# GpSimd makes the lower parts of block two's weights in whole operations in place of quarters

## The chip, the cores and the metric

The kernel runs on one core of a Trainium2 chip. The core has five engines, each with its own instruction stream: TensorE (PE in the profile; PEld are its weight loads), VectorE (DVE), ScalarE (ACT), GpSimd (POOL) and SyncE (SP), which issues most of the transfers. They wait for each other by semaphores. Tiles of 128 partitions lie in SBUF; TensorE writes into PSUM (the tile `bank` in the profile). The metric is the device time of one execution in microseconds, as the median of several runs.

## What is computed

The input is 256 tokens of 1024 features, float32. The reference runs two blocks one after the other. Block one is a mixer of gated delta rules and pooling, then 16 experts that each take their best 32 tokens. Block two projects the tokens by `w_in`, mixes them by sparse attention and by a gated linear attention, projects by `w_out`, and ends with a gated feed-forward part:

```python
def second_block(x, norm_mix, w_in, w_gate_up, ..., norm_final):
    h = rmsnorm(x, norm_mix[l])
    proj = h @ w_in[l]
    (qa, ka, va, qi, ki, wi, qb, kb, vb, gdown, ogate) = jnp.split(proj, offsets, axis=-1)
    o_a = dsa_mixer(...)     # scores of qi, ki, wi choose topk keys for each query, then attention
    o_b = gla_mixer(...)     # chunked linear attention with gates
    ...
    x = x + jnp.concatenate([o_a, o_b], axis=-1) @ w_out[l]
    h = rmsnorm(x, norm_ffn[l])
    x = x + (jax.nn.silu(h @ w_ffn_gate[l]) * (h @ w_ffn_up[l])) @ w_ffn_down[l]
    return rmsnorm(x, norm_final)
```

In `dsa_mixer` the score of a query and a key is a sum over 8 heads of `relu(q.k)` times a weight of that head; the largest scores of a row are kept.

## The kernel before

**Weights in two parts.** The large products outside the experts are made in three products of a rounded type (fp32r): with each factor split into an upper part (the value rounded) and a lower part (what the rounding left), the kernel adds upper x upper, upper x lower and lower x upper (`three`, L1244). So each weight has to be split on the chip before TensorE can use it. Weights come in units: a unit is 128 partitions by 2048 columns (`UNIT`), 1 MB, loaded by SyncE into one of eight slots of the tile `ring`. The same memory, seen as the rounded type, is `slot_r`. ScalarE copies the unit into the upper half of the slot, which rounds it (`split_high`, L1193), and raises `w_hi`. Then the lower part is `value - rounded value`, written over the raw weights: `split_low`, L1218, on GpSimd and, for some units, the second half of the columns on VectorE. `unit_parts` makes TensorE wait for both.

**Which units are shared.** `dve_part(n)` says how many columns VectorE makes. In block two the units are numbered from `SECOND_FIRST`: unit 0 (by another helper, L1227, in quarters) and units 6 to 12 are made by GpSimd alone; of units 1 to 5, 13 to 16 and of all 33 units of the feed-forward part, GpSimd makes the first half and VectorE the second. Units 0 to 12 are columns of `w_in`, 13 to 16 those of `w_out`.

**What sets the order.** The order of each engine is written out by hand: `second_pe`, `second_act`, `second_pool` and `second_dve` for block two, `ff_pe` and so on for the feed-forward part. An engine starts its instructions in that order and waits where a semaphore says so. `second_pool` makes units 0 to 5, clears the state, makes unit 6, then three operations on the tiles of the linear attention (L1708 to L1710: `kdT`, `kbT` and `qbT` times their gates; the last raises `qin_ready`, for which TensorE's `gla_products` waits), then units 7 to 11, then the biases of the attention (L1722) with units 12 to 16 between them. `ff_pool` makes its 33 halves one after the other.

**VectorE's part around it.** `second_dve` makes its halves of units 2 to 5, then the gates (L1810 to L1821), then scores and choice for the two halves of the queries:

```python
def weigh(t, first):         # L1785: score = sum of relu * weight, 8 steps of 128x256 (t = 1) or 128x128 (t = 0)
    ...
            if i + j == 0:
                ins = dve.tensor_scalar(sc, r, w_, None, ALU.mult)                          # L1793
            else:
                ins = dve.scalar_tensor_tensor(sc, r, w_, sc, ALU.mult, ALU.add)            # L1795
```

It calls `weigh(1)`, `weigh(0)`, `choose(1)`, `choose(0)`; `choose` takes the largest eight scores and marks them, again and again (L1805, L1806), and makes the mask (L1807). Behind that come an evacuation of `qa` (L1774) and the triangle of the linear attention (L1832, two operations that raise `att_ready`); TensorE's first `gla_step` waits for it. In the feed-forward part VectorE's steps for one tile are L2113, L2122 and L2124, with ScalarE's L2073 and L2077 between them, and VectorE's halves (L1218) behind.

Of the kernel before, what the change touches and what calls it, by code (L numbers as in the profile page):

```python
# [47 lines left out]
F32 = mybir.dt.float32  # L48
F32R = mybir.dt.float32r
U32 = mybir.dt.uint32  # L50
ALU = mybir.AluOpType
# [91 lines left out]
def build(nc, io, out):  # L143
# [8 lines left out]
    with ctx:  # L152
        def sb(name, shape, dt=F32):
            return ctx.enter_context(nc.sbuf_tensor(name, shape, dt))
# [7 lines left out]
        with ExitStack() as slots:  # L162
            ring_r = [slots.enter_context(nc.sbuf_tensor(f"slot_r{s}", [P, SLOT], F32R)) for s in range(RING)]
        ring = sb("ring", [P, RING, SLOT])
# [418 lines left out]
        def mix1_pool(pool, link):  # L583
# [38 lines left out]
            for n in (2, 3):  # L622
                split_low(pool, N_FIRST + n, False)
# [530 lines left out]
        UNIT = SLOT // 2  # L1154
# [12 lines left out]
        def place(n):  # L1167

            if n < N_FIRST:
                return n % FB_SLOTS, landed(n % FB_SLOTS, "first", n // FB_SLOTS + 1)  # L1170
            if n < SECOND_FIRST:
                s = MIX1_SLOTS[n - N_FIRST]
                return s, landed(s, "mix1")
            m = n - SECOND_FIRST
            if m < N_SECOND:
                return m % SB_SLOTS, landed(m % SB_SLOTS, "second", m // SB_SLOTS + 1)
            m = n - FF_FIRST
            s = FF_SLOTS[m % RING]
            return s, landed(s, "ffn", m // RING + 1)
# [8 lines left out]
        QU = UNIT // 4  # L1188
# [13 lines left out]
        def split_count(n):  # L1202

            return n + 4

        def dve_part(n):

            m = n - SECOND_FIRST
            alone = m <= 0 or SB_SLOTS <= m < len(SECOND_COLS)
            return 0 if alone else UNIT // 2  # L1210

        def split_low(eng, n, on_dve):
            s, _ = place(n)
            start, end = (UNIT - dve_part(n), UNIT) if on_dve else (0, UNIT - dve_part(n))
            eng.wait_ge(S.w_hi, split_count(n))
            step = end - start if on_dve or n < SECOND_FIRST else QU
            for a in range(start, end, step):
                ins = eng.tensor_tensor(ring_r[s][:, a:a + step], ring[:, s, a:a + step], ring_r[s][:, a + UNIT:a + UNIT + step].bitcast(F32),  # L1218
                                        ALU.subtract)
            ins.then_inc(S.w_lo_dve if on_dve else S.w_lo_pool, 1)  # L1220

        def split_low_part(eng, n, i):
# [58 lines left out]
        SECOND_FIRST = N_FIRST + len(MIX1_SLOTS)  # L1281
# [407 lines left out]
        def second_pool(pool, link):  # L1689
# [11 lines left out]
            for n in range(1, 6):  # L1701
                split_low(pool, SECOND_FIRST + n, False)
            pool.wait_ge(S.proj2_out, 2)
            pool.memset(stateB, 0.0).then_inc(S.st_ready, 1)
            split_low(pool, SECOND_FIRST + 6, False)
            pool.wait_ge(S.gexp2_ready, 3)
            pool.wait_ge(S.rows2_evac, 4)
# [800 lines left out]
```

## Time and profile before

| what | us |
|---|---|
| median of 3 runs | 1473.89 |
| lowest and highest run | 1472.91, 1476.92 |
| profiled execution | 1473.17 |
| its span, from the first to the last instruction | 1471.4 |
| TensorE, VectorE, ScalarE, GpSimd busy | 1108.8, 350.6, 308.7, 310.0 |
| GpSimd: lower parts in quarters, L1218, 112 of 128x512 | 177.1 |
| GpSimd: lower parts in whole units, L1218, 11 of 128x2048, all in block one | 50.4 |

The page gives an engine's busy time as a sum over stages that have different limits. The stages here are block one's mixer (to some 200 us), the experts (to some 1105 us, filled by the transfers of their weights), block two's mixer (to some 1275 us) and the feed-forward part. A row of the timeline has a start, a busy time, the engine, the line, the operation with its output and inputs, the shape and how often it came in a row; in brackets, how long the engine stood idle ahead of it and what ended that. The start counts from the first instruction of the span.

### The profile page before, as it was taken

How to read it: one execution, taken by the hardware profiler on the slowest of the kernel's cores; microseconds unless marked ns; L12 is line 12 of the kernel's file. 1: busy time of each engine (PE TensorE's matmuls, PEld its weight loads, DVE VectorE, ACT ScalarE, POOL GpSimd, SP SyncE). 2: the span in 40 equal slices, each digit the busy share in tenths (PEclk: the TensorE clock that was granted, in tenths of full speed). 3: DMA queues.
4: the chain of work that ended last, by engine and by line, in shares of the span. 5: the costliest groups of instructions: out<-in, count | busy, mean ns of one | idle time of the engine just before them, and what ended most of it. 6: DMA issues, size and time to landing. Idle time of an engine off the chain costs nothing.

```text
span 1471.4 us, 19597 instructions
## 1 busy us (share of the span) xinstructions
PE 1108.8 (75%) x8315; PEld 630.9 (43%) x8315; DVE 350.6 (24%) x717; ACT 308.7 (21%) x455; POOL 310.0 (21%) x216
## 2 busy tenths in 40 slices
PE   6999985656766666566675665675668789999997
PEld 6998631211311211211121121131117778999996
DVE  5486510100100001001010010010005834453332
ACT  5753200000000000000000000000006517453442
POOL 5896000000000000000000000000006745385660
PEclk9999988978777887888787798888869989999999
DMA  8510989999999999999999999999999422475540
GB/s 285 173 33 10 423 329 429 426 428 428 429 428 428 428 428 428 429 428 430 428 429 428 428 428 429 428 430 427 428 414 225 147 86 87 165 243 180 173 143 29
DMA packets 94999, 478.04 MB, mean 325 GB/s; under 512 B 11066, under 2 KB 64185, under 8 KB 70361
## 3 DMA queue, kind: packets, MB, share of 16 engines
q1 hardware_dynamic: 94064, 475.76, 79.9%
q10 hardware_dynamic: 873, 1.39, 0.3%
q8 instruction: 48, 0.79, 0.2%
q14 instruction: 14, 0.11, 0.0%
HBM read 475.88 MB, written 1.25 MB: 324 GB/s over the span
## 4 chain that ended last, share of the span: by engine, by line
DMA 57%; PE 37%; DVE 4%; SPq 1%; ACT 1%; issue 1%; ACTq 0%; DVEq 0%
DMA ring<-in_expert_w_down 19%; DMA ring<-in_expert_w_gate 19%; PE bank L1244 19%; DMA ring<-in_expert_w_up 17%; PE bank L969 4%; PE bank L2024 4%; PE bank L985 1%; DVE work L1795 1%; PE bank L409 1%; PE bank L426 1%; PE bank L422 1%; PE bank L1411 0%; PE bank L824 0%; SPq L1183 0%; DVE work L1806 0%
## 5 line engine op out<-in xcount | busy, mean ns | idle before, releaser
L969 PE MATMUL bank<-ring,work 128*32 128x512 f32 x2032 | 318.6, 761 | 209.8 <-DMA ring<-in_expert_w_up 123.5
L969 PEld LDWEIGHTS bank<-ring,work 128*32 128x32 f32 x2032 | 62.0, 125 | 458.2 <-DMA ring<-in_expert_w_up 206.8
L1218 POOL TENSOR_TENSOR slot_r<-ring,slot_r 128x512 fp32r<-128x512 f32 (+1 forms) x123 | 227.5, 1877 | 118.9 <-ACT slot_r L1193 118.8
L1227 POOL TENSOR_TENSOR slot_r<-ring,slot_r 128x512 fp32r<-128x512 f32 x16 | 21.5, 1365 | 975.6 <-ACT slot_r L1193 964.6
L985 PE MATMUL bank<-ring,work 128*32 128x512 f32 x1024 | 163.6, 777 | 79.5 <-DMA ring<-in_expert_w_down 75.4
L1244 PE MATMUL bank<-slot_r 128*128 128x256 f32 (+2 forms) x1080 | 162.8, 291 | 11.5 <-DVE chan L2343 4.7
L1244 PEld LDWEIGHTS bank<-slot_r 128*128 128x128 f32 (+1 forms) x1080 | 147.2, 194 | 15.6 <-DVE chan L2343 5.0
L1035 DVE TENSOR_TENSOR work<-work,bank 128x512 f32<-128x512 f32 x16 | 11.0, 687 | 512.1 <-PE bank L969 512.1
L1244 PE MATMUL bank<-work_r,slot_r 128*128 128x256 f32 x704 | 126.6, 281 | 0.7 <-DVE chan_r L1748 0.7
L1193 ACT ACTIVATE slot_r<-ring 128x2048 fp32r<-128x2048 f32 x63 | 118.6, 1903 | 1.6 <-DMA ring<-in_w_in 1.6
L985 PEld LDWEIGHTS bank<-ring,work 128*32 128x32 f32 x1024 | 32.3, 128 | 193.1 <-DMA ring<-in_expert_w_down 120.4
L1043 DVE TENSOR_TENSOR hres<-hres,bank 128x512 f32<-128x512 f32 x64 | 44.0, 687 | 293.7 <-PE bank L997 293.7
L1244 PEld LDWEIGHTS bank<-work_r,slot_r 128*128 128x128 f32 x704 | 108.8, 189 | 1.4 <-issue 0.9
L1244 PE MATMUL bank<-chan_r,slot_r 128*128 128x256 f32 x352 | 98.5, 280 | 0.0
L997 PE MATMUL bank<-chan,work 128*128 128x512 f32 x128 | 67.3, 663 | 13.3 <-ACT chan L1018 13.3
L1018 ACT ACTIVATE chan<-bank,work 128x512 f32<-128x512 f32 x32 | 20.3, 684 | 265.6 <-PE bank L985 265.6
L1012 ACT ACTIVATE work<-bank 128x512 f32<-128x512 f32 x16 | 9.6, 597 | 314.4 <-PE bank L975 314.4
L1010 ACT ACTIVATE work<-bank 128x512 f32<-128x512 f32 x16 | 9.6, 597 | 276.2 <-PE bank L969 276.2
L1244 PEld LDWEIGHTS bank<-chan_r,slot_r 128*128 128x128 f32 x352 | 66.0, 188 | 0.4
L1218 DVE TENSOR_TENSOR slot_r<-ring,slot_r 128x1024 fp32r<-128x1024 f32 x42 | 58.0, 1385 | 32.7 <-ACT slot_r L1193 32.7
L2024 PE MATMUL bank<-slot_r,work_r 128*128 128x512 f32 x264 | 63.1, 395 | 0.0
L2024 PEld LDWEIGHTS bank<-slot_r,work_r 128*128 128x128 f32 x264 | 48.9, 188 | 11.0
(395 smaller groups left out, 1027.8 us busy)
## 6 DMA issues: line engine op xcount, KB each, us to landing
ring<-in_expert_w_up SPq DMA_DIRECT2D x64, 2048.0 KB, 35.7
ring<-in_expert_w_down SPq DMA_DIRECT2D x64, 2048.0 KB, 35.7
ring<-in_expert_w_gate SPq DMA_DIRECT2D x63, 2048.0 KB, 35.6
ring<-in_w_in SPq DMA_DIRECT2D x23, 1024.0 KB, 7.8
ring<-in_w_ffn_gate SPq DMA_DIRECT2D x11, 1024.0 KB, 6.1
ring<-in_w_ffn_up SPq DMA_DIRECT2D x11, 1024.0 KB, 5.3
ring<-in_w_ffn_down SPq DMA_DIRECT2D x11, 1024.0 KB, 4.8
ring<-in_w_out SPq DMA_DIRECT2D x8, 1024.0 KB, 4.9
```

Source lines behind the costliest of these rows:

```text
L409: ins = pe.matmul(bank[2 * i][a, cs(h)], level_tile(i)[a, cs(h)], eye[a] if li == 0 else xm(i)[a, cs(h)], start=True, stop=True)
L422: ins = pe.matmul(wing(bank[2 * i + 1], 0)[a, cs(h)], xtm(i)[a, cs(h)], p1m(i)[a, cs(h)], start=True, stop=True)
L969: ins = pe.matmul(bank[b][32 * j:32 * j + 32, :], xg[:, 2 * s + kk, a * CAP:(a + 1) * CAP], w_[:, kk * FF + j * W5:kk * FF + (j + 1) * W5] ...
L985: ins = pe.matmul(bank[YB[dh]][32 * q:32 * q + 32, :], hT[:, q * P + 32 * s:q * P + 32 * s + 32], w_[:, q * D + dh * W5:q * D + (dh + 1) * ...
L997: pe.matmul(bank[(LAST_SB[t] if final else SB)[dh]][:, :], selT[:, t * P:(t + 1) * P], yo[:, dh * W5:(dh + 1) * W5], start=True, stop=True ...
L1018: act.activation(yo[:, dh * W5:(dh + 1) * W5], bank[YB[dh]][:, :], ACT.Copy, scale=gate_now)\
L1043: dve.tensor_tensor(part, part, bank[from_][:, :], ALU.add).then_inc(S.scat_added, 1)
L1193: act.activation(ring_r[s][:, UNIT:2 * UNIT], ring[:, s, 0:UNIT], ACT.Copy).then_inc(S.w_hi, 1)
L1218: ins = eng.tensor_tensor(ring_r[s][:, a:a + step], ring[:, s, a:a + step], ring_r[s][:, a + UNIT:a + UNIT + step].bitcast(F32), ALU.subtract)
L1227: ins = eng.tensor_tensor(ring_r[s][:, at:at + q], ring[:, s, at:at + q], ring_r[s][:, at + UNIT:at + UNIT + q].bitcast(F32), ALU.subtract)
L1244: ins = pe.matmul(out_, x_, y_, start=first and i == 0, stop=last and i == 2, skip_group_check=apart)
L2024: ins = pe.matmul(bank[2 * t + half][:, :], a[:, f, tok], b[:, f, half * W5:(half + 1) * W5], start=(g == 0 and f == 0 and i == 0), stop=( ...
```

## The change

`split_low` loses its loop. Before, GpSimd's share of a unit of block two or of the feed-forward part (numbers from `SECOND_FIRST` on) was made in operations of a quarter unit (`QU`, 512 columns): four for a whole unit, two for a half. Now each share is one operation, 2048 or 1024 columns wide, as it already was on VectorE and in block one. Unit 0 of block two keeps its quarters (`split_low_part`). The semaphore goes up once, behind the last operation, before and now.

```diff
@@ -1213,10 +1213,8 @@
             s, _ = place(n)
             start, end = (UNIT - dve_part(n), UNIT) if on_dve else (0, UNIT - dve_part(n))
             eng.wait_ge(S.w_hi, split_count(n))
-            step = end - start if on_dve or n < SECOND_FIRST else QU
-            for a in range(start, end, step):
-                ins = eng.tensor_tensor(ring_r[s][:, a:a + step], ring[:, s, a:a + step], ring_r[s][:, a + UNIT:a + UNIT + step].bitcast(F32),
-                                        ALU.subtract)
+            ins = eng.tensor_tensor(ring_r[s][:, start:end], ring[:, s, start:end], ring_r[s][:, start + UNIT:end + UNIT].bitcast(F32),
+                                    ALU.subtract)
             ins.then_inc(S.w_lo_dve if on_dve else S.w_lo_pool, 1)
```

GpSimd's instructions in block two, from unit 1 to the biases, before (a row is an instruction with its shape, `x10` ten of them in a row):

```order
L1218 TENSOR_TENSOR slot_r<-ring,slot_r 128x512 x10
L1704 MEMSET chan 128x512
L1218 TENSOR_TENSOR slot_r<-ring,slot_r 128x512 x4
L1708 TENSOR_TENSOR chan<-chan,work 128x512
L1709 TENSOR_TENSOR work<-work 128x512
L1710 TENSOR_TENSOR work<-work,chan 128x512
L1218 TENSOR_TENSOR slot_r<-ring,slot_r 128x512 x20
```

The same place now; the lines of the file stand two higher:

```order
L1216 TENSOR_TENSOR slot_r<-ring,slot_r 128x1024 x5
L1702 MEMSET chan 128x512
L1216 TENSOR_TENSOR slot_r<-ring,slot_r 128x2048
L1706 TENSOR_TENSOR chan<-chan,work 128x512
L1707 TENSOR_TENSOR work<-work 128x512
L1708 TENSOR_TENSOR work<-work,chan 128x512
L1216 TENSOR_TENSOR slot_r<-ring,slot_r 128x2048 x5
```

Nothing has moved past anything: ten quarters have become five halves, and 24 quarters six whole units. Behind this place it is the same: unit 12 becomes one operation, units 13 to 16 and the feed-forward part's 33 shares become 37 halves. The other engines' instructions are the same.

## Rows read from the trace of the kernel before

**Rows 1.** The page, busy time by engine (share of the span), instructions.
```profile
PE 1108.8 (75%) x8315; PEld 630.9 (43%) x8315; DVE 350.6 (24%) x717; ACT 308.7 (21%) x455; POOL 310.0 (21%) x216
```

**Rows 2.** TensorE's waits, 1108 to 1300 us: total, times, longest.
```profile
PE bank L1378 <- DVE ring L1832: 11.8, 1, 11.8
PE bank L1244 <- DVE slot_r L1757: 4.4, 1, 4.4
...
PE bank L1365 <- POOL work L1710: 0.8, 1, 0.8
```

**Rows 3.** VectorE's timeline in `weigh` and `choose`: start, busy us, what.
```profile
1148.89 0.34 DVE L1793 TENSOR_SCALAR work<-work,cols 128x256 f32<-128x256 f32 x1
1149.26 2.57 DVE L1795 SCALAR_TENSOR_TENSOR work<-work,cols 128x256 f32<-128x256 f32 x5
1151.86 1.92 DVE L1795 SCALAR_TENSOR_TENSOR work<-cst,cols,work 128x256 f32<-128x256 f32 x2
1153.82 1.20 DVE L1793 TENSOR_SCALAR work<-work,cols 128x128 f32<-128x128 f32 x1
1155.06 6.56 DVE L1795 SCALAR_TENSOR_TENSOR work<-work,cols 128x128 f32<-128x128 f32 x5
1161.66 2.53 DVE L1795 SCALAR_TENSOR_TENSOR work<-cst,cols,work 128x128 f32<-128x128 f32 x2
...
1172.28 0.67 DVE L1807 TENSOR_SCALAR work<-work 128x256 f32<-128x256 f32 x1
```

**Rows 4.** GpSimd's timeline in the same stretch, and the next unit behind it.
```profile
1151.96 5.56 POOL L1218 TENSOR_TENSOR slot_r<-ring,slot_r 128x512 fp32r<-128x512 f32 x4 [10.57 <-ACT slot_r L1193]
...
1160.15 1.33 POOL L1710 TENSOR_TENSOR work<-work,chan 128x512 f32<-128x512 f32 x1
1161.43 19.98 POOL L1218 TENSOR_TENSOR slot_r<-ring,slot_r 128x512 fp32r<-128x512 f32 x16
1196.23 5.06 POOL L1218 TENSOR_TENSOR slot_r<-ring,slot_r 128x512 fp32r<-128x512 f32 x4 [14.83 <-ACT slot_r L1193]
```

**Rows 5.** Timelines of GpSimd and VectorE in block one.
```profile
18.50 13.72 POOL L1218 TENSOR_TENSOR slot_r<-ring,slot_r 128x2048 fp32r<-128x2048 f32 x3 [0.51 <-ACT slot_r L1193]
...
29.91 2.35 DVE L2382 TENSOR_SCALAR cols<-cols 128x16 f32<-128x16 f32 x1
...
69.75 1.99 POOL L2312 TENSOR_TENSOR ring<-ring 128x1084 f32<-128x1084 f32 x1
...
70.62 1.15 DVE L631 TENSOR_TENSOR cols<-cols 128x16 f32<-128x16 f32 x1
```

**Rows 6.** ScalarE's timeline: the upper parts of unit 7 and of 8 to 10.
```profile
1155.69 1.90 ACT L1193 ACTIVATE slot_r<-ring 128x2048 fp32r<-128x2048 f32 x1
...
1163.90 5.51 ACT L1193 ACTIVATE slot_r<-ring 128x2048 fp32r<-128x2048 f32 x3
```

**Rows 7.** Timelines of VectorE and GpSimd ahead of `weigh`.
```profile
1134.09 5.68 DVE L1218 TENSOR_TENSOR slot_r<-ring,slot_r 128x1024 fp32r<-128x1024 f32 x3
...
1140.41 1.26 DVE L1811 TENSOR_SCALAR work<-work 128x512 f32<-128x512 f32 x1
...
1145.76 0.43 DVE L1815 TENSOR_SCALAR work<-work 128x512 f32<-128x512 f32 x1
...
1136.47 4.45 POOL L1218 TENSOR_TENSOR slot_r<-ring,slot_r 128x512 fp32r<-128x512 f32 x2 [1.16 <-ACT slot_r L1193]
```

**Rows 8.** Timelines of GpSimd and VectorE in one feed-forward round.
```profile
1317.89 7.06 POOL L1218 TENSOR_TENSOR slot_r<-ring,slot_r 128x512 fp32r<-128x512 f32 x4 [2.08 <-ACT slot_r L1193]
...
1323.50 0.42 DVE L2113 TENSOR_TENSOR work<-bank,work 128x256 f32<-128x256 f32 x1 [2.18 <-PE bank L1244]
```

**Rows 9.** Windows: busy us of each engine (instructions), granted TensorE clock, DMA share, GB/s.
```profile
1121.90:1127.00 5.10, 5.08 (x24) 5.01 (x25) 2.64 (x5) 4.23 (x9) 0.19 (x1) 0.50 0.47 124
...
1180.90:1185.00 4.10, 4.10 (x13) 2.98 (x14) 0.53 (x1) 0.00 (x0) 0.50 (x1) 0.50 0.02 4
...
1290.00:1350.00 60.00, 60.00 (x435) 56.53 (x435) 28.58 (x38) 29.09 (x31) 44.66 (x26) 1.00 0.61 205
```

## Prediction

> **What bounds the kernel now.** I read the page's busy line first: GpSimd (POOL) works 310.0 of 1471.4 us [rows 1], and none of it lies in the middle of the run, where the experts' weights stream in. The change touches block two and the feed-forward part behind it, so I read who keeps TensorE waiting there [rows 2]. From 1108 to 1300 us the longest wait by far is one of 11.8 us, just before 1181 us, for VectorE (DVE, L1832, the attention triangle of the linear mixer). GpSimd itself releases TensorE late only once, by 0.8 us (L1710). Behind 1290 us TensorE is busy all the time [rows 9]. So of the stages that change, one has an engine other than TensorE on its end: the VectorE chain of `weigh` and `choose` up to 1181 us. Every us that it gains or loses, TensorE loses or gains; what stands behind it is TensorE's own work, and no transfer is waited for there.
>
> That chain is the next view, as a timeline [rows 3]. In `weigh(1)` a step L1795 on 128x256 takes 2.57 / 5 = 0.51 us. Then, from 1152.39 us, steps of half that size take 1.2 to 1.3 us each: 1.20, 6.56 / 5 = 1.31, 2.53 / 2 = 1.26. With the last 256-wide one (1.92 - 0.51 = 1.41) these are nine steps, and they end at 1161.66 + 2.53 = 1164.19 us. The timeline of GpSimd shows why [rows 4]: from 1151.96 us it runs the four quarters of weight unit 6, three operations on the linear mixer's tiles (L1708 to L1710), then sixteen quarters of units 7 to 10, without a pause until 1181.41 us. Each is 1.25 to 1.4 us long, and beside each of them exactly one VectorE step gets done. All nine read their tensors from SBUF. A VectorE step with two inputs from SBUF (or a tensor-scalar one from SBUF to SBUF) here waits for the GpSimd operation that is running, goes, and the next GpSimd operation is already under way when the following step comes. The searches of `choose` (L1805, L1806) run beside the same quarters at full speed and are not held.
>
> **How long such a wait is** depends on whether it ends with the operation. Block one shows that, since GpSimd makes whole units there [rows 5]: three 128x2048 operations from 18.50 us on take 13.72 us, 4.57 us each, so the third ends at 32.22 us; a VectorE step on 16 columns, started at 29.91 us, takes 2.35 us and ends at 32.26 us, 0.04 us behind it. Likewise a two-input step on 16 columns at 70.62 us ends at 71.77 us, where a GpSimd operation 1084 wide ends at 71.74 us. Both were held until the operation was over, not until a part of it was.
>
> **The change part by part.** In block two and the feed-forward part 112 GpSimd operations of a quarter unit become 49: 7 whole units (6 to 12) and 42 halves. Nothing is moved past anything; no wait and no transfer is added. What it removes: four free quarters take 5.06 us [rows 4], one whole operation 4.57 us [rows 5], so 0.49 us a unit, about 0.16 us for each of 63 operations removed, some 10 us of GpSimd's time. On the path this is worth at most the 0.8 us that TensorE waits for L1710, and even there nothing, since TensorE stands 11.8 us idle a little later for VectorE.
>
> What it adds is the length of VectorE's waits, and I follow the two engines through from 1151.96 us. Unit 6 is one operation: 4.57 us and the passage of a VectorE step, for which I take (5.56 - 5.06) / 3 = 0.17 us [rows 4]: it ends at 1156.7 us. The first of the nine, which came through at 1153.78 us, comes through at about 1157.0 us. L1708 to L1710 take 1161.43 - (1151.96 + 5.56) = 3.9 us as now, to 1160.6 us, and let three steps through. Then come units 7 to 10, four operations of 4.57 us and about 0.1 us of passage each, to 1160.6 + 4 x 4.67 = 1179.3 us. They let four steps through. That is eight of nine; the ninth finds GpSimd idle, because the upper part of unit 11 is made only after 1181 us (GpSimd idles 14.83 us before it [rows 4]). With 0.15 us for the eighth and at most 0.5 us for the ninth, `weigh` ends at 1179.9 us in place of 1164.19: **15.7 us later**. In `choose`, L1807 was held too (0.67 us, where the same form took 0.34 us free [rows 3]); GpSimd being idle by then, 0.3 us come back.
>
> Does GpSimd really run through? Unit 7's upper part, by ScalarE, is ready 1155.69 + 1.90 - 1153.78 = 3.8 us behind the chain's step that ended at 1153.78 us [rows 3, 6], so at the latest at 1160.8 us where GpSimd is free at 1160.6: a gap of 0.2 us at most. Unit 8's is ready at 1163.90 + 1.90 = 1165.80 us, 4.3 us behind L1710's end (1160.15 + 1.33) [rows 4, 6], and unit 7 takes 4.6 us; units 9 and 10 follow 5.51 / 3 = 1.84 us apart. A small gap lets one step slip through free, but then the ninth step takes the place behind unit 10, and the end is the same. Only two slips free the chain from an operation.
>
> Ahead of that stretch, VectorE's halves of units 3 to 5 take 5.68 us between GpSimd's, and L1811 is held to 1.26 us where the same form took 0.43 us [rows 7]. With a half operation in place of two quarters (2.4 us, half of 4.57 and a little, where it held on for 4.45), VectorE's last half comes through some 0.8 us later, and L1811 then finds GpSimd done and takes 0.8 us less: together nothing, between -0.5 and +0.5.
>
> The feed-forward part costs nothing as long as its cover holds. VectorE's and GpSimd's halves start on the same signal, VectorE first; GpSimd's four quarters take 7.06 us from 1317.89 us, and the next VectorE step stands idle 2.18 us before it starts [rows 8]. A half operation of 2.4 us keeps VectorE's second half about 1.2 us longer, inside these 2.18 us; without them it would be 1.2 us in each of ten rounds, 12 us.
>
> The clock: after the wait of 11.8 us TensorE runs at half of full clock (1.2 GHz) for 4.1 us, and after a shorter one of 4.4 us for 5.1 us [rows 2, 9]. It falls back now already, so a longer wait adds nothing that these rows show; between the two lies 1 us at half clock, so I allow 0.5 us either way.
>
> **A rule of the skill.** No row shows a two-input VectorE step behind an operation wider than 1084. The Trainium skill, "SBUF — State Buffer", section "Who interferes with whom", says of exactly that pair, a VectorE instruction with two SBUF inputs and a GpSimd one that reads SBUF, that the one issued first keeps the shared ports for its whole instruction, and it speaks against this change; by it each of the five long waits is a full 4.6 us, the sum above. The rows alone vouch for a wait of 2.35 us.
>
> **The sum.** 15.7 - 0.3 = 15.4 us, and 0 from the stretches before and behind. The profiled execution took 1473.17 us (span 1471.4): 1488.6 us. It lies 0.7 us below the median of the runs, 1473.89, against which I predict: 1489 us. Bounds: were a long wait only the 2.35 us that a row shows, five of them would cost 5 x (2.35 - 1.28) = 5.4 us: 1479. I take the whole operation, as both held steps ended with theirs. A measurement here can tell about 0.3% (4.4 us) from no change.
>
> **Rivals.**
> - *GpSimd pauses between units 7 and 10*, by half a us or more, since ScalarE is late: two steps slip through, and one whole operation drops out of the chain: 4.7 us less, 1484; two such pauses, 1480. Against it: the 0.3 us in hand at unit 8 and 2.7 us at each of units 9 and 10.
> - *The ports are given up inside a long operation* (not slower). If GpSimd lets VectorE in between parts of a whole unit, about once in 1.3 us, the nine steps take what they take now and the time stays at 1473 to 1474 us; it decides if a step behind a whole unit waits less than about 1.4 us. Were it let in at once, nine waits of some 0.9 us would go, and the time would be 1466. Against it stand both held steps of [rows 5]; for it only that neither is of this form and width.
> - *The feed-forward cover does not hold*: VectorE falls behind in every round and TensorE waits, 12 us more: 1501. It needs twice the delay that I work out.
> - *The change does not do what it says* can be left out: the built program shows the whole and half operations in the places named.
>
> **How the numbers follow.** My forecast has 0.78 (its own range 1485 to 1493: 0.5 us for the stretch before, 0.5 us for the clock, and as much again for the passages, the rest for the runs' own spread of 4 us); a pause of GpSimd 0.10; ports given up inside 0.09, of which 0.02 for the faster case; the feed-forward 0.03. The range 1481 to 1493 takes in the forecast and most of the pauses, and leaves out the last two cases. Faster by over 0.3%: 0.02; within: 0.07; slower: 0.91.
>
> **What would show it.** In the changed profile TensorE's wait for L1832 (two lines higher in the file) should be 27 us in place of 11.8, with VectorE's steps L1793 and L1795 at 4 to 5 us each, five of them, beside GpSimd's operations of 4.6 us that follow each other without a gap; the nine steps should end near 1180 us and `choose` should run as now. The feed-forward part should show TensorE without idle time and the same length. I am wrong in the mechanism if the steps beside a whole unit stay near 1.3 us, and in the size if GpSimd stands idle between units 7 and 10, or if TensorE shows new waits behind 1300 us.

## The result, and the profile after

| | median us | lowest to highest | runs |
|---|---|---|---|
| before | 1475.30 | 1472.91 to 1476.92 | 4 |
| changed | 1489.91 | 1489.26 to 1490.97 | 4 |

The changed kernel takes 1.0101 times the time of the one before (95% interval 1.0083 to 1.0119): 14.6 us slower, by the interval 12 to 18 us. The forecast was 1489 us. Two of the four runs of before took over 1476.7 us; the 45 further runs of the same kernel that the experiments are measured against have medians of 1473.23 and 1472.83 us, and from those 1489.91 us is 16.7 to 17.1 us away. The profiled execution of the changed kernel took 1489.88 us, with a span of 1488.1 us, 16.7 us longer than that of before. Lines of the changed file stand two lower in number, from L1216 (before L1218) on.

First the busy line of the page. GpSimd works 12.6 us less than before [rows 1], and VectorE 28.3 us more, though it does the same work: the wait of a held step counts as busy time, as the rows below show.

```profile
PE 1100.8 (74%) x8315; PEld 628.1 (42%) x8315; DVE 378.9 (25%) x717; ACT 308.6 (21%) x455; POOL 297.4 (20%) x153
```

TensorE's waits from 1108 to 1320 us, longest first (total us, times, longest):

```profile
PE bank L1376 <- DVE ring L1830: 27.4, 1, 27.4
PE bank L1242 <- DVE slot_r L1755: 2.6, 1, 2.6
...
PE bank L1363 <- POOL work L1708: 0.3, 1, 0.3
```

TensorE's wait for the triangle of the linear attention has gone from 11.8 [rows 2] to 27.4 us; the one for GpSimd's L1708 (before L1710) has shrunk from 0.8 to 0.3. The timeline of VectorE in the same stretch as [rows 3] (start, busy us, line, operation; x5 is five in a row):

```profile
1150.54 2.57 DVE L1793 SCALAR_TENSOR_TENSOR work<-work,cols 128x256 f32<-128x256 f32 x5
1153.14 5.24 DVE L1793 SCALAR_TENSOR_TENSOR work<-cst,cols,work 128x256 f32<-128x256 f32 x2
1158.41 1.20 DVE L1791 TENSOR_SCALAR work<-work,cols 128x128 f32<-128x128 f32 x1
1159.65 16.41 DVE L1793 SCALAR_TENSOR_TENSOR work<-work,cols 128x128 f32<-128x128 f32 x5
1176.10 4.85 DVE L1793 SCALAR_TENSOR_TENSOR work<-cst,cols,work 128x128 f32<-128x128 f32 x2
...
1189.03 0.29 DVE L1805 TENSOR_SCALAR work<-work 128x256 f32<-128x256 f32 x1
```

and of GpSimd, as [rows 4]:

```profile
1153.23 4.87 POOL L1216 TENSOR_TENSOR slot_r<-ring,slot_r 128x2048 fp32r<-128x2048 f32 x1 [13.10 <-ACT slot_r L1193]
...
1160.87 1.34 POOL L1708 TENSOR_TENSOR work<-work,chan 128x512 f32<-128x512 f32 x1
1162.16 18.25 POOL L1216 TENSOR_TENSOR slot_r<-ring,slot_r 128x2048 fp32r<-128x2048 f32 x4
```

The first of the nine held steps is the second of the two merged at 1153.14 us; the nine end at 1176.10 + 4.85 = 1180.95 us. One by one, the five long ones and the last read (VectorE's timeline in narrow windows):

```profile
1153.66 4.72 DVE L1793 SCALAR_TENSOR_TENSOR work<-cst,cols,work 128x256 f32<-128x256 f32 x1
...
1162.39 4.57 DVE L1793 SCALAR_TENSOR_TENSOR work<-work,cols 128x128 f32<-128x128 f32 x1
...
1166.99 4.57 DVE L1793 SCALAR_TENSOR_TENSOR work<-work,cols 128x128 f32<-128x128 f32 x1
...
1171.60 4.47 DVE L1793 SCALAR_TENSOR_TENSOR work<-work,cols 128x128 f32<-128x128 f32 x1
...
1176.10 4.47 DVE L1793 SCALAR_TENSOR_TENSOR work<-cst,cols,work 128x128 f32<-128x128 f32 x1
...
1180.60 0.35 DVE L1793 SCALAR_TENSOR_TENSOR work<-cst,cols,work 128x128 f32<-128x128 f32 x1
```

GpSimd's unit 6 ends at 1153.23 + 4.87 = 1158.10 us, and the step started at 1153.66 us ends at 1158.38. Units 7 to 10 end at about 1166.8, 1171.4, 1175.9 and 1180.4 us, and each time a step that began just after the unit did ends about 0.15 us behind it. The ninth step, with GpSimd idle, takes 0.35 us: the step itself is that short, all else is waiting.

TensorE's restart behind the wait, before and now (its timeline):

```profile
1180.89 1.12 PE L1378 MATMUL bank<-chan,work 128*64 128x256 f32 x2 [11.77 <-DVE ring L1832]
...
1197.23 1.11 PE L1376 MATMUL bank<-chan,work 128*64 128x256 f32 x2 [27.39 <-DVE ring L1830]
```

Where the 16.7 us between the two spans lie: unit 6 starts at 1153.23 in place of 1151.96 us, 1.3 us that come from the stages ahead (VectorE's last steps for the experts, L1043, start at 1108.51 in place of 1105.29 us, and nothing up to them was changed); from there to the end of the ninth step it is 27.72 in place of 12.23 us, **15.5 us more**; from there TensorE restarts after 16.28 in place of 16.70 us, 0.4 less; and from the restart to the end of the span it is 290.8 in place of 290.5 us, 0.3 more.

### The profile page after: what moved, and what is told of

Its sections match the earlier page's. It is cut to its first block, busy times and chain, and to the rows that moved or that the text cites. A ratio compares the mean times of both kernels' runs of the same rounds, so it can differ in the third digit from the quotient of the medians.

```text
span 1488.1 us, 19534 instructions
## 1 busy us (share of the span) xinstructions
PE 1100.8 (74%) x8315; PEld 628.1 (42%) x8315; DVE 378.9 (25%) x717; ACT 308.6 (21%) x455; POOL 297.4 (20%) x153
## 4 chain that ended last, share of the span: by engine, by line
DMA 56%; PE 36%; DVE 5%; SPq 1%; ACT 1%; issue 1%; ACTq 0%; DVEq 0%
DMA ring<-in_expert_w_down 20%; DMA ring<-in_expert_w_gate 19%; PE bank L1242 19%; DMA ring<-in_expert_w_up 17%; PE bank L2022 4%; PE bank L969 4%; DVE work L1793 2%; PE bank L985 2%; PE bank L409 1%; PE bank L426 1%; PE bank L422 1%; PE bank L1409 0%; DVE slot_r L1216 0%; DVE work L1804 0%; PE bank L1427 0%
## 5 line engine op out<-in xcount | busy, mean ns | idle before, releaser
L969 PE MATMUL bank<-ring,work 128*32 128x512 f32 x2032 | 317.0, 759 | 210.7 <-DMA ring<-in_expert_w_up 126.5
L1216 POOL TENSOR_TENSOR slot_r<-ring,slot_r 128x1024 fp32r<-128x1024 f32 (+1 forms) x60 | 214.8, 3593 | 142.7 <-ACT slot_r L1193 142.7
L985 PE MATMUL bank<-ring,work 128*32 128x512 f32 x1024 | 159.0, 757 | 89.5 <-DMA ring<-in_expert_w_down 85.4
L1043 DVE TENSOR_TENSOR hres<-hres,bank 128x512 f32<-128x512 f32 x64 | 44.0, 688 | 298.8 <-PE bank L997 298.8
L1216 DVE TENSOR_TENSOR slot_r<-ring,slot_r 128x1024 fp32r<-128x1024 f32 x42 | 71.2, 1699 | 32.5 <-ACT slot_r L1193 32.5
```

The source lines that it names most:

```text
L969: ins = pe.matmul(bank[b][32 * j:32 * j + 32, :], xg[:, 2 * s + kk, a * CAP:(a + 1) * CAP], w_[:, kk * FF + j * W5:kk * FF + (j + 1) * W5] ...
L985: ins = pe.matmul(bank[YB[dh]][32 * q:32 * q + 32, :], hT[:, q * P + 32 * s:q * P + 32 * s + 32], w_[:, q * D + dh * W5:q * D + (dh + 1) * ...
L1043: dve.tensor_tensor(part, part, bank[from_][:, :], ALU.add).then_inc(S.scat_added, 1)
L1216: ins = eng.tensor_tensor(ring_r[s][:, start:end], ring[:, s, start:end], ring_r[s][:, start + UNIT:end + UNIT].bitcast(F32), ALU.subtract)
```

## The experiments

The theory: a VectorE step with two inputs from SBUF waits until the running GpSimd operation is over, and when GpSimd runs without a pause, one such step comes through for each of its operations, however wide. The rivals were that the wide operations cost something by themselves or in the feed-forward part, that each wide unit costs the same, and that GpSimd's own time is what counts. The first four runs share one set of runs of the kernel before (median 1473.23 us, 26 runs), the last two another (1472.83 us, 19 runs).

### The change without units 6 to 10

```diff
-            step = end - start if on_dve or n < SECOND_FIRST else QU
+            step = QU if not on_dve and 6 <= n - SECOND_FIRST <= 10 else end - start
```

> The change everywhere but in units 6 to 10 of block two, which keep their quarters; units 1 to 5, 11 to 16 and the 33 of the feed-forward part are whole operations or halves. My theory (VectorE gets one two-input step in for each GpSimd operation, and this costs only where VectorE is the engine waited for, beside units 6 to 10): no difference from the kernel before, within 1 us, and TensorE's wait for L1832 is again 11.8 us. Rival (the feed-forward halves or the ones ahead of weigh cost something too): several us of the 14.6 remain, above all as waits of TensorE behind 1300 us.

Measured: 1474.02 us, a ratio of 1.0006 (0.9995 to 1.0016): no difference, by the interval from 0.7 us less to 2.4 us more. The wait for L1832 is the old one. TensorE's waits behind 1300 us list none, though the halves are all there; the window from 1300 to 1360 us shows it busy throughout:

```profile
PE bank L1378 <- DVE ring L1832: 11.8, 1, 11.8
```

```profile
1300.00:1360.00 60.00, 60.00 (x417) 55.67 (x416) 32.56 (x37) 28.36 (x28) 42.14 (x13) 1.00 0.59 196
```

So 42 halves and two whole units (11 and 12) cost nothing that can be measured here, and the price lies in the five operations of units 6 to 10.

### Unit 6 alone, and units 7 to 10 alone

```diff
-            step = end - start if on_dve or n < SECOND_FIRST else QU
+            step = end - start if on_dve or n < SECOND_FIRST or n - SECOND_FIRST == 6 else QU
```

> Only unit 6 is one operation, all else quarters as before. My theory, by counting steps: one step of weigh comes through behind unit 6 (4.7 us), three behind L1708 to L1710 (3.9 us), four behind the quarters of unit 7 and one behind the first quarter of unit 8 (five of 1.32 us): the chain ends at 1151.96 + 4.74 + 3.9 + 6.6 = 1167.2 us in place of 1164.2, so 3.1 us slower than the kernel before. Rival (each of the five wide units costs the same, 15.5 / 5): also 3.1 us; it is the next run that tells them apart.

Measured: 1476.15 us, 1.0020 (1.0011 to 1.0029), 2.9 us slower (1.6 to 4.3). VectorE's timeline shows one long step, then all others at 1.2 to 1.3 us:

```profile
1151.13 5.24 DVE L1795 SCALAR_TENSOR_TENSOR work<-cst,cols,work 128x256 f32<-128x256 f32 x2
1156.41 1.20 DVE L1793 TENSOR_SCALAR work<-work,cols 128x128 f32<-128x128 f32 x1
1157.64 6.58 DVE L1795 SCALAR_TENSOR_TENSOR work<-work,cols 128x128 f32<-128x128 f32 x5
1164.26 2.58 DVE L1795 SCALAR_TENSOR_TENSOR work<-cst,cols,work 128x128 f32<-128x128 f32 x2
```

```diff
-            step = end - start if on_dve or n < SECOND_FIRST else QU
+            step = end - start if on_dve or n < SECOND_FIRST or 7 <= n - SECOND_FIRST <= 10 else QU
```

> Only units 7 to 10 are one operation each, unit 6 and all else in quarters. My theory: the four quarters of unit 6 and L1708 to L1710 let seven of the nine steps through as before; the eighth waits for unit 7, the ninth for unit 8 (1161.43 + 2 x 4.65 = 1170.7 us in place of 1164.2), so 6.6 us, and up to 0.6 us more where L1807 meets unit 10: 6.6 to 7.2 us slower than the kernel before. Rival (each wide unit costs the same 3.1 us): 12.4 us slower.

Measured: 1480.34 us, 1.0049 (1.0035 to 1.0063), 7.1 us slower (5.2 to 9.3), where the counting of steps gave 6.6 to 7.2 and a fixed price 12.4. Only the last two steps are long ones, and L1807 takes 0.90 us in place of 0.67 [rows 3]:

```profile
1152.67 1.20 DVE L1793 TENSOR_SCALAR work<-work,cols 128x128 f32<-128x128 f32 x1
1153.91 6.56 DVE L1795 SCALAR_TENSOR_TENSOR work<-work,cols 128x128 f32<-128x128 f32 x5
1160.51 9.17 DVE L1795 SCALAR_TENSOR_TENSOR work<-cst,cols,work 128x128 f32<-128x128 f32 x2
...
1177.76 0.90 DVE L1807 TENSOR_SCALAR work<-work 128x256 f32<-128x256 f32 x1
```

The two parts cost 2.9 and 7.1 us, together 10.0, and the whole 14.6 (16.7 against the runs of before that these two share). The traces show the same without the runs' spread: from the start of unit 6 (1151.21 and 1150.81 us in these two runs) `weigh` ends after 12.23 us before, after 15.63 and 18.87 us in these two, and after 27.72 us in the changed kernel, so 3.4 and 6.6 us later, and 15.5 for the whole. Units 9 and 10 hold no step of `weigh` while unit 6 lets four steps through, and one each, for 4.6 us, once it lets only one through. The counting of steps gives that; a fixed price for a wide unit doesn't.

### The other way: eighths

```diff
-            step = end - start if on_dve or n < SECOND_FIRST else QU
+            step = end - start if on_dve or n < SECOND_FIRST else QU // 2 if 6 <= n - SECOND_FIRST <= 10 else QU
```

> Units 6 to 10 in eighths of a unit (256 columns), all else as before. My theory: a step of weigh waits for an operation of about 0.74 us (the biases L1722 of that width take this) in place of 1.3: eight steps beside unit 6 and one beside L1708, some 8 x 0.74 + 1.3 = 7.2 us in place of 11.8, so 4 to 5 us faster than the kernel before, although GpSimd itself needs some 0.6 us more for each unit. Rival (what counts is GpSimd's own time, with its cost for each operation): the same or up to 3 us slower.

Measured: 1469.51 us, 0.9974 (0.9965 to 0.9984), 3.7 us faster (2.4 to 5.2), though GpSimd needs longer (6.31 us for unit 6, beside eight steps, in place of 5.56 [rows 4]):

```profile
1150.82 6.31 POOL L1218 TENSOR_TENSOR slot_r<-ring,slot_r 128x256 fp32r<-128x256 f32 x8 [10.57 <-ACT slot_r L1193]
```

```profile
1152.13 0.65 DVE L1793 TENSOR_SCALAR work<-work,cols 128x128 f32<-128x128 f32 x1
1152.81 3.72 DVE L1795 SCALAR_TENSOR_TENSOR work<-work,cols 128x128 f32<-128x128 f32 x5
1156.57 2.01 DVE L1795 SCALAR_TENSOR_TENSOR work<-cst,cols,work 128x128 f32<-128x128 f32 x2
```

The steps take 3.72 / 5 = 0.74 us, one of GpSimd's eighths. TensorE's wait for L1832 falls by 5.0 us, to 6.8:

```profile
PE bank L1378 <- DVE ring L1832: 6.8, 1, 6.8
```

That the time falls by less, 3.7 us, agrees with a longer stretch at half clock behind the restart, over 8.6 us in the profiled execution where the kernel before has 4.1 [rows 9]; from the restart to the end of the span it is 292.5 us in place of 290.5:

```profile
1175.50:1184.10 8.60, 8.60 (x30) 6.64 (x31) 1.87 (x5) 0.00 (x0) 7.57 (x12) 0.50 0.01 2
```

### Units 6 to 10 behind weigh

```diff
-            split_low(pool, SECOND_FIRST + 6, False)
             pool.wait_ge(S.gexp2_ready, 3)
...
             pool.tensor_tensor(qbT, qbT, eb, ALU.mult).then_inc(S.qin_ready, 1)
-            for n in range(7, 12):
+            pool.wait_ge(S.relu_used, 8)
+            for n in range(6, 12):
                 split_low(pool, SECOND_FIRST + n, False)
```

> The kernel before, with quarters, but GpSimd makes L1708 to L1710 first and starts units 6 to 10 only when all steps of weigh are through (it waits for relu_used to reach 8). My theory: L1708 to L1710 hold three steps, the rest of weigh runs free (0.5 us a 256-wide step, 0.39 a 128-wide one) and ends at about 1158.4 in place of 1164.2 us; TensorE's product with unit 6 may wait 1 to 2 us for it, but TensorE stands idle behind it anyway; L1807 meets a quarter as before. TensorE's wait for L1832 falls from 11.8 to about 6 us and the time by 4 to 6 us, less what the clock takes after TensorE's restart (up to 2 us in the runs so far). Rival (GpSimd's units come too late for TensorE): TensorE shows a new wait for a unit and the time is the same or longer.

Measured: 1467.70 us, 0.9969 (0.9958 to 0.9979), 5.1 us faster than the kernel before (3.1 to 6.2). The operations L1708 to L1710 now hold steps of `weigh(1)`, and `weigh(0)` runs free; its five middle steps take 1.90 us where they took 6.56 [rows 3] and 16.41:

```profile
1148.66 5.33 DVE L1795 SCALAR_TENSOR_TENSOR work<-work,cols 128x256 f32<-128x256 f32 x5
...
1155.40 1.90 DVE L1795 SCALAR_TENSOR_TENSOR work<-work,cols 128x128 f32<-128x128 f32 x5
1157.34 0.74 DVE L1795 SCALAR_TENSOR_TENSOR work<-cst,cols,work 128x128 f32<-128x128 f32 x2
```

```profile
PE bank L1378 <- DVE ring L1832: 5.8, 1, 5.8
```

TensorE's wait is 5.8 us, 6.0 less than before; the 1.4 us that it newly waits ahead of unit 6's products ("issue" in the waits) lie in front of that wait and cost nothing.

The same order with whole operations (the edit above and `step = end - start`):

> The changed kernel with whole operations, but in the order of the run before: L1708 to L1710 first, units 6 to 10 behind weigh. If the whole operations cost only where a two-input or tensor-scalar step of VectorE stands beside them, the 15 us are gone: weigh runs free, and only the two steps L1807 of choose meet whole units, each with a wait of up to 4.6 us (by my count about 1.2 and 2.8 us): 1 to 3 us faster than the kernel before, TensorE's wait for L1832 8 to 10 us. Rival (whole operations cost by themselves, wherever they stand): 10 us or more slower than the kernel before.

Measured: 1471.67 us, 0.9991 (0.9982 to 1.0000), 1.2 us faster than the kernel before or, at the interval's end, the same. The loss is gone with the same whole operations on GpSimd. Left are two steps L1807 of `choose` that meet one:

```profile
1155.70 1.90 DVE L1795 SCALAR_TENSOR_TENSOR work<-work,cols 128x128 f32<-128x128 f32 x5
...
1166.47 1.31 DVE L1807 TENSOR_SCALAR work<-work 128x256 f32<-128x256 f32 x1
...
1173.62 3.10 DVE L1807 TENSOR_SCALAR work<-work 128x128 f32<-128x128 f32 x1
```

```profile
PE bank L1378 <- DVE ring L1832: 9.5, 1, 9.5
```

They take 1.31 and 3.10 us; with GpSimd idle the first form takes 0.29 us (the changed kernel, 1189.03 us). So the rival that a wide operation costs wherever it stands falls. The order behind `weigh`, in quarters, beats both kernels.

## Why the prediction was right, point by point

- **What bounds the stage.** Right: TensorE's wait for L1832 grew by 27.4 - 11.8 = 15.6 us, which is the whole loss. The change without units 6 to 10 shows no loss elsewhere, as far as its interval tells.
- **How long a held step waits.** Right: to the end of the operation, whatever its width. The forecast took this from two rows [rows 5], neither of them of the form and width that mattered; now five two-input steps take 4.47 to 4.72 us beside operations of 4.54 to 4.87. That settles the rival by which VectorE gets in between the parts of a whole unit. The rule of the Trainium skill ("SBUF — State Buffer", section "SBUF: two separate sides" and in it "Who interferes with whom"), a lock for the whole instruction, agrees with all five.
- **One step for each operation.** Right, as the runs on a part of the units show: 2.9 and 7.1 us where counting gave 3.1 and 6.6 to 7.2, and -3.7 where it gave -4 to -5, just short of it. For all it is 14.6, where the sum was 15.4 and the interval reaches from 12 to 18.
- **The sum.** `weigh` was to end 15.7 us later and did so by 15.5; `choose` was to give back 0.3 us at L1807 and gave 0.4 up to TensorE's restart (L1805 is 0.29 in place of 0.67 us). GpSimd did run through from unit 6 to unit 10 without a pause, the point on which the first rival hung. GpSimd's own saving was 12.6 us where some 10 were forecast, and none of it reached the time. The profiled executions differ by 1.3 us more, which lie ahead of the changed stage. That the median came within 1 us of the forecast is in part luck: the mechanism gives 15.1 us, and the 1.3 us ahead of it had not been forecast.
- **The stretch ahead of weigh.** Right: from the start of GpSimd's unit 2 (1126.81 us before, 1128.23 now) VectorE's last half ends after 13.64 us in place of 12.96 [rows 7], 0.7 later where I had put 0.8, and L1809 takes 0.43 in place of 1.26. To the start of the step behind it (L1810, before L1812) it is 14.74 us now and 14.89 before, 0.15 less. Before, then now:

```profile
1141.70 0.69 DVE L1812 TENSOR_TENSOR work<-work 128x512 f32<-128x512 f32 x1
...
1134.73 7.14 DVE L1216 TENSOR_TENSOR slot_r<-ring,slot_r 128x1024 fp32r<-128x1024 f32 x3
...
1142.51 0.43 DVE L1809 TENSOR_SCALAR work<-work 128x512 f32<-128x512 f32 x1
1142.97 0.69 DVE L1810 TENSOR_TENSOR work<-work 128x512 f32<-128x512 f32 x1
```

- **The feed-forward cover.** Right that it costs nothing, and about the delay: VectorE's second half takes 2.76 us where it took 1.66, 1.1 us more where some 1.2 were counted on. In the six full rounds from 1353 us on the idle time ahead of the next step has gone from 2.18 us [rows 8] to 1.07 or 1.08. TensorE never waits. But a cover that is used up need not cost the 1.2 us a round that the prediction put on it: in two rounds now (L2111 at 1314.04 and 1326.89 us) the held half leaves no idle time at all, as already in two rounds before (1296.26 and 1308.18 us), and TensorE does not wait there either. How late VectorE may come before TensorE waits was not measured. Before, then now:

```profile
1319.65 1.66 DVE L1218 TENSOR_TENSOR slot_r<-ring,slot_r 128x1024 fp32r<-128x1024 f32 x1 [0.58 <-ACT slot_r L1193]
...
1311.36 2.76 DVE L1216 TENSOR_TENSOR slot_r<-ring,slot_r 128x1024 fp32r<-128x1024 f32 x1 [0.58 <-ACT slot_r L1193]
1314.04 0.41 DVE L2111 TENSOR_TENSOR work<-bank,work 128x256 f32<-128x256 f32 x1
```

- **The clock.** The 0.5 us allowed either way held in the changed kernel, by chance: half clock lasts 4.8 us behind the restart in place of 4.1 and costs 0.3 us. In other runs it cost up to 2 us more than before (below), so the allowance was too small. It did not decide anything here.

## What to carry to other kernels

When a step of one engine waits for a whole operation of another, the width of that operation is the unit of the wait: here a chain of short VectorE steps on the path advanced by one for each GpSimd operation beside it, 0.74 us a step beside 256 columns, 1.3 beside 512 and 4.6 beside 2048. Wide operations were cheaper for GpSimd and cost nothing where VectorE was not waited for, so choose the width by who stands beside it, or start the background work behind the short chain. That gave 5.1 us where eighths gave 3.7; the intervals of the two overlap, so which is better is not shown. To price such a change, count the steps and the operations that stand beside each other in order, and do not add up a price for each operation.

## What the runs showed of the hardware that I had not expected

Behind TensorE's idle time its stretch at half clock (1.2 GHz) varies more than the two cases of [rows 9] let expect. Granted clock 0.50, from the restart at L1378 on, of three profiled executions: the first experiment (8.4 us from the restart at 1182.0 us), the fifth (2.9 us from 1175.1 us) and, for comparison, the changed kernel (L1376, 4.8 us from 1197.2 us). The idle time ahead was 11.8, 5.8 and 27.4 us, so the length does not follow the idle time. The first experiment, whose row starts just behind the restart as the others do:

```profile
1182.10:1190.30 8.20, 8.20 (x28) 6.25 (x29) 1.84 (x5) 0.00 (x0) 0.44 (x1) 0.50 0.01 2
```

The fifth experiment:

```profile
1175.10:1177.90 2.80, 2.80 (x9) 2.00 (x10) 0.52 (x1) 0.00 (x0) 2.80 (x3) 0.50 0.03 6
```

The changed kernel:

```profile
1197.30:1202.00 4.70, 4.70 (x15) 3.40 (x16) 0.48 (x1) 0.00 (x0) 0.00 (x0) 0.50 0.01 3
```

From the restart to the end of the span it is 292.4, 289.9 and 290.8 us, so a difference of this kind is worth up to 2.5 us between two executions. All eight traces bear that out: the half-clock stretch behind the restart lasts from 2.9 to 8.7 us, and the time from the restart to the end, less half of that stretch (what half clock loses), is between 288.1 and 288.5 us in every one, with halves or quarters in the feed-forward part. What sets the length of the stretch is left open; no run was made for it.

The searches of `choose` are not held at all. From the clearing ahead of the first eight rounds (L1803, in the changed file L1801) to L1807 behind them it is 8.02 us in the fifth experiment, where GpSimd runs quarters without a pause all the while, 8.02 us in the sixth, where it runs whole units, and 8.01 us in the changed kernel, where it is idle. The fifth experiment, the clearing and L1807:

```profile
1158.15 0.11 DVE L1803 MEMSET work<- 64x64 f32 x1
...
1166.17 0.91 DVE L1807 TENSOR_SCALAR work<-work 128x256 f32<-128x256 f32 x1
```

The changed kernel, the clearing:

```profile
1181.02 0.11 DVE L1801 MEMSET work<- 64x64 f32 x1
```

So these two operations (L1805 and L1806 before, each with one tensor from SBUF) can stand beside GpSimd's work. Held in these runs were steps with two tensors from SBUF, and tensor-scalar steps from SBUF to SBUF (L1807, 0.91 us here and 0.29 with GpSimd idle), though these read one tensor; other forms were not looked at.
